# Loading two cache slabs through GpSimd's DMA queue instead of SyncE's

### What does this kernel compute?

```python
def dilated_attention_step(q, k, v, cache, win, dil, rel_bias, h0):
    t = q.shape[1]
    lc = cache.shape[1]
    n_keys = win // dil + 1
    kv_all = jnp.concatenate([cache, jnp.stack([k, v], axis=2)], axis=1)
    idx = lc + jnp.arange(t)[:, None] - jnp.arange(n_keys)[None, :] * dil
    ...
    kvg = jnp.take(kv_all, jnp.maximum(idx, 0), axis=1)
    ...
    s = jnp.einsum('bthd,btjhd->bhtj', q, kvg[:, :, :, 0], ...) * SCALE + bias[:, None, :]
    ...
    o = jnp.einsum('bhtj,btjhd->bthd', p.astype(v.dtype), kvg[:, :, :, 1])
    return o, jnp.moveaxis(lse, 1, 2), kv_all[:, t:]
```

### What does the change do?

The loads of the two slabs move from SyncE's program to GpSimd's. SyncE still waits for the slot of the slab and then goes on to its next weight block. GpSimd waits for the same count of `chunk_used`, and the keys' loads are placed behind its third pair of small copies (`QBD`), the values' loads between two of its cache copies. The loads count on two semaphores of their own, on which TensorE and the stores wait.

```diff
--- before.py
+++ after.py
@@ -113,7 +113,7 @@
 
 NG = P - 1
 SPREAD = ((0, 112), (112, NG))
-KEPT_IN = {C_KEYS: 4, C_VALUES: 6}
+KEPT = (C_KEYS, C_VALUES)
 
 
 RUN = 6 * 1024
@@ -293,6 +293,7 @@
 
         first_keys_in = sem("first_keys_in")
         tz_out, kv_out, copy_out, y_out = sem("tz_out"), sem("kv_out"), sem("copy_out"), sem("y_out")
+        kept_in = [sem("keys_kept_in"), sem("values_kept_in")]
         kept_out = [sem("keys_kept_out"), sem("values_kept_out")]
         late_copy_out = sem("late_copy_out")
 
@@ -317,7 +318,7 @@
 
         def landed(c):
 
-            return 16 * sum(KEPT_IN.get(n, 1) for n in range(c + 1) if SLOT[n] == SLOT[c])
+            return 16 * sum(SLOT[n] == SLOT[c] and n not in KEPT for n in range(c + 1))
 
         def run_pair(name, runs, step, first, n):
 
@@ -364,15 +365,6 @@
             def pair_rows(w, n):
 
                 return w.rearrange("(m k) p e -> m p k e", k=2)[n]
-
-            def load_kept(c, kv):
-
-                for g, name in enumerate(("c2", "c3")):
-                    for first, last in SPREAD:
-                        p = slice(first, last)
-                        sp.dma_start(kept(c)[p, g], kept_rows(a[name], g, kv, p)).then_inc(raw_in[SLOT[c]], 16)
-                    if kv:
-                        sp.dma_start(kept(c)[NG:P, g], a["cv23"][g, 0:1]).then_inc(raw_in[SLOT[c]], 16)
 
             xa = a["xa"].rearrange("(m k) (q s) t e -> m (k q) (s t) e", k=2, s=2)
             for c in range(CHUNKS):
@@ -384,8 +376,7 @@
                     sp.wait_ge(chunk_used, last + 1)
                     if last in (C_KEYS, C_VALUES):
                         sp.wait_ge(kept_out[int(last == C_VALUES)], 64)
-                if c in (C_KEYS, C_VALUES):
-                    load_kept(c, int(c == C_VALUES))
+                if c in KEPT:
                     continue
                 dst = raw[SLOT[c]][:, :]
                 pair = dst.rearrange("p (k e) -> p k e", k=2)
@@ -445,9 +436,19 @@
                         pool.wait_ge(chunk_used, c)
                         pool.dma_start(*run_pair(*PIECES[n])).then_inc(copy_out, 16)
 
+            def load_kept(c, kv):
+
+                pool.wait_ge(chunk_used, FREED[c - RING] + 1)
+                for g, name in enumerate(("c2", "c3")):
+                    for first, last in SPREAD:
+                        p = slice(first, last)
+                        pool.dma_start(kept(c)[p, g], kept_rows(a[name], g, kv, p)).then_inc(kept_in[kv], 16)
+                    if kv:
+                        pool.dma_start(kept(c)[NG:P, g], a["cv23"][g, 0:1]).then_inc(kept_in[kv], 16)
+
             def store_kept(c, kv):
 
-                pool.wait_ge(raw_in[SLOT[c]], landed(c))
+                pool.wait_ge(kept_in[kv], 96 if kv else 64)
                 for g, name in enumerate(("c2", "c3")):
                     for first, last in SPREAD:
                         p = slice(first, last)
@@ -475,6 +476,7 @@
                 for par in range(2):
                     q = slice(64 * par, 64 * par + 64)
                     nc.gpsimd.tensor_copy(QBD[q, g, :, DS * par:DS * par + DS], QBT[g][q, :, OWN:T]).then_inc(qbd_done, 1)
+            load_kept(C_KEYS, 0)
             shift(shifted, USED[G_KVQA])
             store_kept(C_KEYS, 0)
             pool.wait_ge(turn_copied, 7)
@@ -488,7 +490,9 @@
                 pool.dma_start(o["kvb"][n], NAT[rows:rows + T, g, :]).then_inc(kv_out, 16)
             pool.dma_start(o["kva"], NAT[0:T, G_KVQA, 0:WA]).then_inc(kv_out, 16)
 
-            shift(USED[G_KVQA], USED_CV)
+            shift(USED[G_KVQA], C_KEYS + 2)
+            load_kept(C_VALUES, 1)
+            shift(C_KEYS + 2, USED_CV)
             store_kept(C_VALUES, 1)
             pool.wait_ge(chunk_used, USED_CV)
             pool.wait_ge(kv_out, 16 * 7)
@@ -816,7 +820,10 @@
             free = {"skip_group_check": True}
 
             def chunk(c):
-                pe.wait_ge(raw_in[SLOT[c]], landed(c))
+                if c in KEPT:
+                    pe.wait_ge(kept_in[int(c == C_VALUES)], 96 if c == C_VALUES else 64)
+                else:
+                    pe.wait_ge(raw_in[SLOT[c]], landed(c))
                 return raw[SLOT[c]]
 
             def bias_table():
```

### What does the profiler show before the change?

How to read it: one execution, slowest core, us unless ns; L and a number is a source line. 1 busy time by engine, 2 the same in 40 slices (tenths; PEclk the granted TensorE clock), 3 DMA queues, 4 the chain that set the end, 5 groups by cost and what they waited for, 6 DMA issues and landing times.

```text
span 844.5 us, 6185 instructions; the slowest of 8 cores (834.3 to 844.5 us)
## 1 busy us (share of the span) xinstructions
PE 677.7 (80%) x2772; PEld 249.0 (29%) x2772; DVE 58.5 (7%) x167; ACT 39.9 (5%) x78; POOL 38.2 (5%) x83
## 2 busy tenths in 40 slices
PE   2999999697899999987868877666767678676775
PEld 0333333132244467432322222222212123222221
DVE  0010001010013310000020000000000000000002
ACT  0002000000002100000101100000000000000000
POOL 2006000000003001000000000000000000000000
PEclk9999999899899876798989988999999988999888
DMA  8999999999999999899999999999999999999996
GB/s 251 331 320 307 314 338 330 303 298 328 300 276 300 321 275 338 270 295 316 335 344 342 346 343 348 344 327 331 346 341 343 348 343 345 342 331 345 343 344 177
DMA packets 30566, 270.68 MB, mean 321 GB/s; under 512 B 7593, under 2 KB 9796, under 8 KB 14008
## 3 DMA queue, kind: packets, MB, share of 16 engines
q1 hardware_dynamic: 22972, 256.29, 91.9%
q0 software_dynamic: 3312, 12.41, 4.8%
q10 hardware_dynamic: 4256, 1.59, 1.1%
HBM read 265.11 MB, written 12.09 MB: 328 GB/s over the span
## 4 chain that ended last, share of the span: by engine, by line
DMA 57%; PE 40%; DVE 2%; issue 0%; SPq 0%
PE bank L810 39%; DMA raw<-in_w_f 37%; DMA raw<-in_w_pairs 10%; DMA raw<-in_w_out 8%; DMA raw<-in_w_f_tail 2%; PE bank L813 1%; DVE U L787 0%; DVE X L794 0%; DVE STATS L776 0%; DVE KT L703 0%; DVE Y L794 0%; DVE SA L687 0%; SPq L381 0%; DVE VAR L783 0%; DVE MV L778 0%
## 5 line engine op out<-in xcount | busy, mean ns | idle before, releaser
L810 PE MATMUL bank<-raw,X1T 128*64 128x512 f32 x704 | 185.4, 676 | 68.8 <-DMA raw<-in_w_f 68.8
L810 PE MATMUL bank<-raw,XA 128*64 128x512 f32 (+3 forms) x480 | 168.1, 579 | 24.8 <-DMA raw<-in_w_pairs 24.8
L810 PE MATMUL bank<-raw,XQ 128*64 128x512 f32 x416 | 134.4, 658 | 8.9 <-DMA raw<-in_w_pairs 8.9
L810 PE MATMUL bank<-raw,HT 128*64 128x512 f32 x352 | 90.8, 664 | 34.6 <-DMA raw<-in_w_f 34.2
L810 PEld LDWEIGHTS bank<-raw,X1T 128*64 128x64 f32 x704 | 52.5, 153 | 193.8 <-DMA raw<-in_w_f 97.3
L810 PEld LDWEIGHTS bank<-raw,XA 128*64 128x64 f32 (+1 forms) x480 | 56.5, 160 | 126.2 <-issue 96.1
L810 PEld LDWEIGHTS bank<-raw,HT 128*64 128x64 f32 x352 | 31.1, 151 | 93.4 <-issue 90.6
L810 PEld LDWEIGHTS bank<-raw,XQ 128*64 128x64 f32 x416 | 33.2, 148 | 72.2 <-issue 60.0
L810 PE MATMUL bank<-raw,MIXT 128*64 128x512 f32 x128 | 33.6, 665 | 11.4 <-DMA raw<-in_w_out 11.1
L810 PE MATMUL bank<-raw,OAT 128*64 128x512 f32 x64 | 28.5, 596 | 2.1 <-DMA raw<-in_w_merge 2.1
L803 DVE TENSOR_TENSOR HP<-bank,SG 128x256 f32<-128x256 f32 x11 | 4.7, 425 | 262.8 <-ACT SG L570 262.8
(11 more groups left out here) (198 smaller groups left out, 239.2 us busy)
## 6 DMA issues: line engine op xcount, KB each, us to landing
raw<-in_w_f SPq DMA_DIRECT2D x64, 2048.0 KB, 32.7
raw<-in_w_pairs SPq DMA_DIRECT2D x20, 2048.0 KB, 31.6
raw<-in_w_gates SPq DMA_DIRECT2D x16, 2048.0 KB, 33.3
raw<-in_w_out SPq DMA_DIRECT2D x8, 2048.0 KB, 34.2
raw<-in_w_merge SPq DMA_DIRECT2D x6, 2048.0 KB, 28.0
raw<-in_w_kvqa SPq DMA_DIRECT2D x4, 1536.0 KB, 34.3
out_new_c<-in_c POOLq DMA_DIRECT2D x12, 384.0 KB, 9.2
raw<-in_c SPq DMA_DIRECT2D x4, 896.0 KB, 23.4
```

The costliest lines, as they stand in the source:

```text
L810: return nc.tensor.matmul(out, lhsT, rhs, start=start, stop=stop, **kw)
```

### How long did it take before?

| | |
|---|---|
| median of 3 runs | 843.29 us (843.14 to 856.49) |
| profiled execution: time, span of the slowest core | 846.34 us, 844.5 us |
| spans of the eight cores | 834.3 to 844.5 us |
| TensorE busy | 677.7 us (80%) |
| DMA moved | 270.68 MB, mean 321 GB/s |
| SyncE's weight queue (q1), share of 16 engines | 91.9% |
| GpSimd's queue (q0), share of 16 engines | 4.8%, 12.41 MB |
| chain that ended last, by engine | DMA 57%, PE 40%, DVE 2% |

### Did it help?

Run time went up by 1.1%.

The kernel takes 850.96 us (median of 4 runs, 849.33 to 856.73) against 843.21 us (median of 4) before. The ratio is 1.0106 with a 95% interval of 1.0070 to 1.0142, so it is slower by about one per cent. The ratio compares executions in the chip's faster state only, so it is not the quotient of the two medians. The profiled execution took 850.37 us, and its slowest core, core 3, spans 848.5 us.

What follows compares the result with a forecast made beforehand. TensorE was taken to set the pace where the change acts, transfers the end before and after; 0 for landing, at most 1 us gained in the queue and 0 to 3 us lost to late weight blocks gave about 843 us, between 835 and 852.

Steps and rivals of the forecast that it cites:

- weight blocks that come late: Weights and slabs share the engines, so some weight blocks come a few us later, others earlier; 0 to 3 us lost.
- TensorE sets the pace around the change and the transfers set the end: From 246 to 260 and 330 to 350 us TensorE is always busy; the transfers set the end before and after this stretch.
- the keys would land near 258 us, ten us earlier than before: Keys' load issued by GpSimd at about 237 us, landing some 10 us earlier, from a similar store's 20.3 us median.
- nothing waits for the slab, so its landing costs 0: At TensorE's use of keys and values: neither was waited for, so an earlier landing buys nothing; counted as 0.
- the better mixture of packets only lengthens the idle time: Near 340 us: gain in transfer time from mixing small and large packets only lengthens the idle share, worth 3 us.
- The way to a slower kernel that was named: GpSimd's strictly ordered queue ends the slabs at 352 us, 24 us late: 867 us; chance 0.06 for over 2% slower.
- The rivals: From the experiments: cache copies take the keys' turns, or GpSimd's queue is slow whatever else is in flight; no chances given.

### Why the prediction missed

The prediction was 843 us, no change that can be measured, in a range from 835 to 852 us. The kernel is 1.06% slower (1.0070 to 1.0142), 850.96 us. The median lies in the range because the range is wide: the sum behind it counted nothing for the landing of the slabs and at most 3 us for weight blocks that come late, and the loss of 8 us was not forecast.

The main cause: the keys' slab comes 4.9 to 8.0 us too late for TensorE on all eight cores. In a queue beside SyncE's full one it gets one small packet for each large weight packet and takes 38.7 to 41.8 us from its issue, where it took 32.5 to 36.4 us in SyncE's queue; and GpSimd issues it only 33.6 us before TensorE wants it, where SyncE did so 39.4 us ahead. TensorE frees the ring slots behind the keys later, SyncE issues the next weight block later (at 300.0 us instead of 296.8 on the slowest cores), and the DMA engines, which set the end, stand idle for 8.5 us between 231 and 400 us instead of 2.5 (medians of the cores).

- **That TensorE sets the pace around the change and the transfers set the end.** Right. TensorE was busy without a gap for a slab before, and the chain of waits goes back to weight transfers afterwards.
- **That the keys would land near 258 us, ten us earlier than before.** This is the step that failed: issued at 234.4 us, they landed at 274.6 us, seven later than the 267.6 us of before. That GpSimd would issue the load later than SyncE (231.2 us) was allowed for, with 237 us; the 20 us to its landing were wrong. The time was taken from a store of the same size whose pieces landed in a median of 20.3 us. That was the median of pieces, and the last ones took 33 to 37 us; a slab is in when its last piece is. (The values, which weren't waited for, came at 317.7 us, not near 311.) And a transfer's time was taken as its own, though it is set by what else is in flight: with SyncE holding its next weight blocks back, the same load took 20 to 23 us; with the weights flowing, 39 to 42 us; by ScalarE's queue, in smaller packets, 60 to 63 us. A slab is also about 2.1 MB (two pieces of 896 KB and two of 120 KB), not the 1 MB that was said; the store has the same size, so this didn't enter the sum.
- **That nothing waits for the slab, so its landing costs 0.** Wrong by the step before. The keys had about 3 us of slack (in at 267.6 us, used from 270.6 us), and they came some 7 us too late for TensorE. Of this swing of 10 us on the slowest cores the later issue makes 5.8 us and the longer landing about 4. By these rows a load beside SyncE's queue, but issued as early as SyncE did, would have kept TensorE waiting for at most 2.4 us; that is an estimate (41.8 - 39.4), and no run tried it.
- **That the better mixture of packets only lengthens the idle time.** The mixture is better (310 GB/s instead of 223 from 246 to 260 us), and more idle time follows, but this idle time is not free. From 231 to 400 us the engines have moved less: 295.5 GB/s instead of 304.5, medians of the cores, so 1.5 MB are missing in 169 us. They take 4.5 us at the 341 GB/s of the rest, and the median core's span grew by 3.8 us (839.6 to 843.4 us), the slowest core's by 4.0 us. The two traced executions are 4.0 us apart (846.34 and 850.37 us), and that of the kernel before was 3.1 us above its median, so the rest of the 7.8 us between the medians isn't in these traces and stays open.
- **The way to a slower kernel that was named, a queue that works strictly in order and delays the values behind GpSimd's small store.** The values weren't waited for at all. The loss came by the other slab and by the sharing of the engines. The values became the late slab only where the keys no longer were: with the keys put back with SyncE the values took 43 to 52 us, TensorE waited 5.9 to 15.9 us for them, and the kernel was 1.37% slower than before; with weights held for the keys alone it waited 1.7 to 15.1 us for the values.

The rivals fell. The two cache copies behind the keys are not it: issued later, they left the load at 39 to 41 us and the wait at 5.4 to 7.6 us. GpSimd's queue is not slow: held weights halve its time, and with the keys' slab alone moved the kernel is 0.7% slower by GpSimd's queue and 2.1% by ScalarE's, a hardware queue. Nor is the wait itself the last word: with the weights held for both slabs no core waits, yet the kernel is 0.9% slower (1.0059 to 1.0113), and the engines idle while SyncE holds. Over this and the other kernels of the experiments the extra idle time of the DMA engines and the lost time agree within 3 us, up to 17.8 and 18.0 us with the keys loaded by ScalarE's queue; that the one makes the other is the reading that fits all of them, and is not shown apart from the waits and holds. What the kernel before had, and none of these has, is a single queue in which the slab comes at its turn with all the engines behind it and the next weight block directly after it.

The Trainium skill, "DMA: Bandwidth & Descriptors", section "Queues, rings and completion order", says that each DMA engine goes round the queues that have work for it, one whole packet at a time. The trace agrees: 555 packets against 490 with GpSimd's queue, 821 against 792 with ScalarE's.

### What carries over to other kernels?

A second queue is no express lane: beside a queue that is always full it got its turns by packets here, so a slab in packets of 2 to 4 KB landed late against weights in packets of 14.6 KB, though the engines as a whole moved more. Before a load is moved to a queue of its own, count its packets, multiply by the time of one turn of both queues, and compare the landing with the moment at which it is wanted. Look also at what stands ahead of the load in its new program: here a copy that waits for VectorE put the issue 5.8 us nearer to the use. Where the transfers set the end, judge a change by the idle time of the DMA engines and by the bytes moved at the end of the stretch, not by the waits alone.

### What was unexpected of the hardware?

- The same rows go in fewer packets through GpSimd's queue: the two slabs took 2160 packets from SyncE's and added 1216 to GpSimd's, so a packet of a slab has 3.4 KB by GpSimd's queue and 1.9 KB by SyncE's or ScalarE's. At about equal turns this decides the pace: the keys took 39 to 42 us by GpSimd's queue and 60 to 63 us by ScalarE's.
- Small packets use the engines badly: from 250 to 260 us before the change, when 647 of 699 packets had under 8 KB, the engines moved 208 GB/s with a full share. Mixed with more of the large packets, from 240 to 270 us after it, they moved 316 GB/s.
- TensorE ran at a lower clock behind its wait: the 32 instructions that turn the keys took a median of 272 ns each before, with a granted clock of 1.00 (2.4 GHz) from 260 to 282 us, and 417 ns after the idle 6.7 us, with a mean of 0.58 from 271 to 282 us, so mostly at 1.2 GHz. This adds under a microsecond here: from first to last they took 7.2 us instead of 6.9, since before they had also waited 2.0 us for VectorE.
